# Issuing the first weight loads behind token blocks, and starting the first norm's sums tile by tile

## What was changed

GpSimd issued weight loads 0 to 3 at once and 4 and 5 behind its constants. Now it issues load 0 at once, load 1 when token block 0 has landed, load 2 when block 2 has, loads 3 to 5 when block 4 has (`XL[b]` is the semaphore of token block b). In the first norm alone (`nn == 0`) TensorE waits for each square before the product that takes it, instead of for all 8 of a block before the first.

```diff
@@ sums(nn, bi), TensorE
-                pe.wait_ge(*AC.at("sq", nn, bi))
+                if nn:
+                    pe.wait_ge(*AC.at("sq", nn, bi))
                 for kc in range(8):
+                    if nn == 0:
+                        pe.wait_ge(*AC.at("sq", nn, bi, kc))
                     ins = pe.matmul(PSA[:, b, 0:m], lhsT=onesb[:], rhs=H[:, kc, t0:t0 + m],
                                     start=(kc == 0), stop=(kc == 7))
                 ins.then_inc(*MM.inc("ss", nn, bi))
@@ gpsimd_engine
             pool.memset(EPSC[:], EPS).then_inc(*PO.inc("epsc"))
-            weights(4)
+            weights(1)
             pool.memset(ident[:], 1.0).then_inc(*PO.inc("onesf"))
...
-            weights(2)
+            pool.wait_ge(*XL[0].at(0))
+            weights(1)
+            pool.wait_ge(*XL[2].at(0))
+            weights(1)
+            pool.wait_ge(*XL[4].at(0))
+            weights(3)
             pool.wait_ge(*TL.at(0))
```

## The program it belongs to

```python
def rms_norm(x, g):
    xf = x.astype(jnp.float32)
    y = xf * lax.rsqrt(jnp.mean(xf * xf, axis=-1, keepdims=True) + EPS)
    return (y * g.astype(jnp.float32)).astype(x.dtype)
...
for i in range(4):                       # D_MODEL 1024
    h = rms_norm(x, norm_mix_g[i])
    if i % 2 == 0:                       # pooling mixer and spatial-gating MLP
        z = h @ w_in_ab                  # columns: xa, ga, u, v, gb
        pooled = causal_multi_pool(xa)   # trailing means over 2, 4, 8, 16 tokens
        ya = einsum(pooled, pool_maps) * pool_scale * silu(ga)
        ...
    else:
        ...                              # gated short convolution
    x = x + out
    x = x + cross_attend(rms_norm(x, norm_xattn_g[i]), k, v, w_q[i], w_o[i])
y = rms_norm(x, norm_final_g)
```

## Baseline

| | before |
|---|---|
| median of 3 runs | 2912.07 us (2910.8 to 2912.25) |
| profiled execution, its own time | 2913.84 us |
| span of its slowest core | 2912.3 us (cores 2906.7 to 2912.3) |
| TensorE busy | 2750.3 us, 94% of the span |
| VectorE busy | 1496.4 us, 51% |
| ScalarE busy | 952.7 us, 33% |
| start of the first square | 40.89 us |
| start of the first sum on TensorE | 45.29 us |
| weight loads of 0.5 MB, issue to landing, whole span | 6.1 us, median |
| token loads of 2 MB, issue to landing | 41.0 us, median |

### Profiler output for the unedited kernel

How to read it: one execution, slowest core, us unless ns; L and a number is a source line. 1 busy time by engine, 2 the same in 40 slices (tenths; PEclk the granted TensorE clock), 3 DMA queues, 4 the chain that set the end, 5 groups by cost and what they waited for, 6 DMA issues and landing times.

```text
span 2912.3 us, 50244 instructions; the slowest of 8 cores (2906.7 to 2912.3 us)
## 1 busy us (share of the span) xinstructions
PE 2750.3 (94%) x18415; PEld 1577.2 (54%) x18544; DVE 1496.4 (51%) x2570; ACT 952.7 (33%) x2026; POOL 182.1 (6%) x348
## 2 busy tenths in 40 slices
PE   2899899999999999999999999999999999999997
PEld 0455755555555555545545576545555555554553
DVE  1764533556544445464667553354655443545556
ACT  2430322464222022235533132135532211223463
POOL 0000000011000000001000000001000000000110
PEclk9999999999999999999999999999999999999999
DMA  8033155276332421246632315448533431214475
GB/s 203 10 52 63 28 100 91 39 129 121 62 57 51 73 37 30 37 79 110 115 72 33 67 23 92 77 66 133 100 64 63 76 59 31 50 30 75 74 125 152
DMA packets 75803, 214.80 MB, mean 74 GB/s; under 512 B 10064, under 2 KB 24016, under 8 KB 75376
## 3 DMA queue, kind: packets, MB, share of 16 engines
q0 software_dynamic: 48384, 173.04, 36.2%
q1 hardware_dynamic: 27184, 38.55, 4.8%
HBM read 367.05 MB, written 19.62 MB: 133 GB/s over the span
## 4 chain that ended last, share of the span: by engine, by line
PE 91%; DVE 4%; ACT 2%; issue 2%; DMA 1%; DVEq 0%; SPq 0%; ACTq 0%
PE PSA L296 75%; PE PSA L430 3%; PE PSA L311 2%; PE PSA L527 2%; PE PSA L549 2%; DMA XP<-xt 1%; PE PSA L372 1%; PE PSA L538 1%; DVE TT L999 1%; PE PSA L381 1%; PE PSA L561 1%; ACT H L682 1%; PE PSA L575 1%; DVE H L918 1%; PE PSA L454 0%
## 5 line engine op out<-in xcount | busy, mean ns | idle before, releaser
L296 PE MATMUL PSA<-H,WB 128*128 128x416 bf16 (+2 forms) x8660 | 1584.7, 344 | 14.4 <-ACT TT L813 4.4
L296 PEld LDWEIGHTS PSA<-H,WB 128*128 128x128 bf16 x8704 | 850.9, 98 | 710.9 <-issue 25.4
L296 PE MATMUL PSA<-YA,WB 128*128 128x512 bf16 (+2 forms) x3264 | 679.2, 364 | 23.6 <-DVE YA L1031 5.9
L296 PEld LDWEIGHTS PSA<-YA,WB 128*128 128x128 bf16 x3328 | 319.3, 98 | 341.1 <-issue 26.2
L682 ACT ACTIVATE H<-XP 128x512 bf16<-128x512 f32 (+1 forms) x296 | 179.0, 617 | 338.4 <-DVE XP L925 338.4
L925 DVE TENSOR_TENSOR XP<-PSA,XP 128x512 f32<-128x512 f32 x256 | 176.2, 690 | 192.7 <-PE PSA L296 191.4
L1122 DVE TENSOR_TENSOR TT<-PSA,TT 128x416 f32<-128x416 f32 (+1 forms) x160 | 93.8, 588 | 317.1 <-PE PSA L296 315.2
L1246 POOL DMA_DIRECT2D WB<-wst x208 | 111.0, 536 | 2105.2 <-PE PSA L296 1891.5
L918 DVE SCALAR_TENSOR_TENSOR H<-XP,GV,RS 128x512 bf16<-128x512 f32 x256 | 178.2, 749 | 98.1 <-ACT RS L677 98.1
L826 ACT ACTIVATE YA<-PSA 128x416 bf16<-128x416 f32 (+1 forms) x160 | 82.1, 514 | 273.0 <-PE PSA L296 272.9
L813 ACT ACTIVATE TT<-PSA 128x416 f32<-128x416 f32 (+1 forms) x160 | 81.9, 514 | 266.8 <-PE PSA L296 254.2
(11 more groups left out here) (125 smaller groups left out, 1905.2 us busy)
## 6 DMA issues: line engine op xcount, KB each, us to landing
WB<-wst POOLq DMA_DIRECT2D x200, 512.0 KB, 6.1
TT<-ckt POOLq DMA_DIRECT2D x64, 512.0 KB, 11.6
TT<-cv POOLq DMA_DIRECT2D x64, 512.0 KB, 12.3
XP<-xt SPq DMA_DIRECT2D x4, 2048.0 KB, 41.0
yt<-XP SPq DMA_DIRECT2D x4, 2048.0 KB, 8.6
TT<-memt SPq DMA_DIRECT2D x16, 128.0 KB, 8.0
nmk<-TT SPq DMA_DIRECT2D x16, 128.0 KB, 9.5
nmv<-TT SPq DMA_DIRECT2D x16, 128.0 KB, 11.3
```

What stands on the lines that cost most here:

```text
L296: ins = pe.matmul(PSA[:, b, 0:m], lhsT=wv[:, kc, col0:col0 + 128], rhs=src[:, kc, t0:t0 + m], start=(kc == 0), stop=(kc == nk - 1))
```

## Timing with the edit

The kernel now needs 0.89% less time.

The changed kernel takes 2887.58 us, the median of its five runs, against 2912.25 us before on the same chip; the ratio is 0.9911 with a 95% interval of 0.9895 to 0.9927, so it is faster by 0.7 to 1.05%. The profiled execution took 2887.58 us, its cores 2881.1 to 2885.8 us.

What follows compares the result with a forecast made beforehand. TensorE bounds the kernel nearly throughout (busy 94%), but waits in the first 90 us, where the change acts. Terms of 15.7 + 4.6 + 6.2 give 26.5 us, less 1.5 us: 2887 us, between 2879 and 2900.

Steps and rivals of the forecast that it cites:

- Block 0's landing: At the start, block 0's tokens land 15.7 us sooner, near 24 us, without the share of 2.25 MB of weights.
- Block 1's sums: TensorE's sums of block 1 end 13.6 us after block 0's landing instead of 18.7, giving another 4 to 5 us.
- Blocks 2 and 3: Sums started behind the first square end about 0.5 us after the last, 3.1 us less for each block.
- Slower products after sparser sums: In the products that follow sparser sums, a slower clock costs 1.5 us.
- The way to a slower kernel: Token loads fill the queues, the second weight lands 30 us after block 0: 2918 us; chance of slower 0.03.

## Afterwards

### Why the prediction was right

The forecast was 2887 us, and 2887.58 us were measured. The total was right; of its four terms one was right and three were off, by +2.8, -3.5 and +1.5 us. These nearly cancel, so that the total came within 1 us is luck.

**Main cause.** The kernel before asked for six weights and the tokens at once, and TensorE could do nothing before block 0's tokens. With only one weight ahead, block 0's squares start at 20.8 us instead of 39.3 (medians over the cores). With the loads alone changed the kernel took 16 us less (ratio 0.9944), with the sums alone 12 us (0.9959), with both 26 us (0.9911). What is won in the first 90 us stays won: the squares of block 4, at 88.5 us before the change, start at 62.6 us after it, 25.9 us sooner, and the last instruction of a core is 23.9 to 27.2 us sooner.

**Block 0's landing, forecast 15.7 us sooner: measured 18.5 us** (core 0: 20.5). The forecast took only the weights' share away, 19.2 us of the 16 engines for 2.75 MB. That part measured 14.8 us on core 0. But the token queue's part, which the forecast left as it was, shrank too, from 17.1 to 11.6 us: fewer bytes of later blocks had moved by then (3.22 MB instead of 4.08), and the packets of a MB took 3.6 us instead of 4.2. With a second weight ahead again, block 0 came 2.9 us later, the price of 0.5 MB. The Trainium skill, "DMA: Bandwidth & Descriptors", section "Queues, rings and completion order", says that each engine goes round the queue rows for which it has work, a packet at a time. The trace agrees so far as it shows weights and tokens side by side, at 48.5 and 43.1% of the engines' time, until block 0 has landed.

**Block 1's sums, forecast another 4.6 us sooner: measured 1.1 us** (their end moved from 56.6 to 37.0 us, 19.6 in all against 18.5 at block 0). This is the term that was mis-sized most. It had these sums end 13.6 us after block 0's landing; they ended 17.5 us after it. Two waits did that. The first is block 1's tokens, which the forecast did not weigh: it had the sums ready 12.7 us after block 0's landing, but ScalarE stood 2.3 to 4.8 us for these tokens on seven of eight cores. The second is the second weight, put at 10 us from issue to landing; it took 12.2 to 13.9 us. Its wait stands ahead of block 1's sums in TensorE's program, so these began 1.3 to 6.9 us after block 1's first square, on three cores with 6.7 to 8.4 us of TensorE's idle time put down to the weight. In a kernel where TensorE asks for that weight only after block 1's sums (run on another chip), they began 0.8 us after the first square on all cores and ended 1.9 us sooner, still 15.8 us after block 0's landing. The weight is thus 1.7 of the 3.9 us that were missed. The rest is put down to the tokens by the waits alone, as no run took that wait away. The tile-by-tile sums of blocks 0 and 1 brought 1.6 us (38.6 us with the loads alone changed, 37.0 with both) where 3.0 us each were possible, and the two parts of the change overlap by 4 us (17.1 + 12.8 against 25.9 at block 4's squares).

**Blocks 2 and 3, forecast 6.2 us: measured 6.3 us** (19.6 us of lead at the end of block 1's sums, 25.9 at block 4's squares). The mechanism was as forecast: sums of 4.2 us beside the squares end 0.7 us behind them, where sums of 3.57 us after them ended 3.7 us behind, 3.0 us for each block.

**Slower products after sparser sums, forecast 1.5 us lost: not seen.** The forecast gave no row for this loss, and the medians over the cores show none. On core 0 the sixteen products behind block 2's sums took 4.12 us before and 3.30 us after:

```profile
71.72 4.12 PE L296 MATMUL PSA<-H,WB 128*128 128x416 bf16 x16
```

```profile
44.95 3.30 PE L296 MATMUL PSA<-H,WB 128*128 128x416 bf16 x16
```

The windows of core 0, before and then changed, name the stretch, its length, the engines' busy time and number, the granted clock, the DMA share and GB/s:

```profile
72.00:76.00 4.00, 3.84 (x16) 1.69 (x14) 1.13 (x2) 3.09 (x5) 0.00 (x0) 0.75 0.01 2
```

```profile
44.90:48.90 4.00, 3.35 (x17) 1.52 (x15) 0.81 (x2) 3.49 (x5) 0.98 (x2) 0.91 1.00 318
```

The granted clock is 0.91 of full speed there instead of 0.75, that is, a smaller part of the stretch runs at 1.2 GHz and more at 2.4. Core 0 is a strong case, though. Over the eight cores these products took 3.42 to 4.12 us before (median 3.76) and 3.23 to 3.92 us after (3.50). With the loads alone changed, and the sums packed as before, they took 3.40 to 4.19 us (4.07); with the sums alone changed, 3.23 to 3.93 us (3.41). In the median the products behind spread sums were the quicker ones, but the cores overlap. The reason was not looked for by a run.

**The way to a slower kernel**, as the forecast had it, was a second weight landing 30 us after block 0 and block 0 only 3 us earlier. Neither came: the longest landing of a weight on any core in the first 140 us was 19.5 us. Full queues are a real danger, though: with all five later weights issued together behind block 0, block 2's squares start at 52.2 us instead of 42.2, for want of the tokens of blocks 1 and 2, and 11 us of the gain are lost (ratio 0.995 instead of 0.9911). The waits of the weight loads for blocks 2 and 4 carry that much of the result.

**What stays open.** Up to block 0's landing on core 0 the token queue still moved 3.22 MB, of which block 0 is some 2 MB; holding back the later token blocks too was not tried. Of core 0's lead of 29.6 us at 110 us, 3 us are gone at the end; the other cores lost at most some 5 us and gained up to 2.4. On core 0 one wait of TensorE, for VectorE's scaled v tile between 250 and 310 us, grew from 3.5 to 5.7 us. It was not tried whether its cause is the earlier start or chance.

### What to carry to other kernels

At a start that waits for one large transfer, count the bytes of every queue that stand ahead of it, and issue the rest in the order of need, each load behind the landing of one that is needed sooner. Then look for the next landing that ends a wait: here it was the second weight and block 1's tokens, and two improvements to the same stretch gave 4 us less than their sum. A wait for data should stand right before its use in the engine's program, not at the head of the loop: moving it let block 1's sums end 1.9 us sooner in the trace, too little for the time to show.

### What the runs showed of the hardware

- In the changed kernel a weight load of 0.5 MB, alone in its queue beside the token loads, took 12.2 to 13.9 us to land, when issued at 18 to 22 us; the first one, issued at 1.6 us, took 6.5 to 7.6 us (eight cores each).
- On core 0 token packets took less time when fewer weight packets ran beside them: 17.1 us of the 16 engines for 4.08 MB before (4.2 us for each MB), 11.6 us for 3.22 MB after (3.6).
- In the median TensorE's products lost nothing behind sums spread over 4.2 us with 2.6 us of idle time before them, against sums packed into 3.57 us with 6.2 us before them: over 4 us from the start of the products behind block 2's sums the granted clock was 0.87 in the changed kernel and 0.89 with the sums alone, 0.80 before and 0.72 with the loads alone (medians of eight cores, which overlap, 0.76 to 1.00 against 0.71 to 0.89 in the first and the third).
